# Expert tiles of 128 rows in one main and one place tile for each expert, with foreign weights gathered straight into the slot

### Which function is being tuned?

```python
p_grp = softmax(hf @ w_rg + b_rg);  p_top, g_idx = top_k(p_grp, 1)      # one of 4 groups
le_sel = (hf @ w_re + b_re)[group g_idx]                                # 8 experts in it
ev, ei = top_k(le_sel, 2);  ew = softmax(ev) * p_top                    # two experts a token
for e in range(32):                                                     # D 1024, D_EXPERT 512
    hid = silu(hf @ w1[e]) * (hf @ w3[e])
    out = out + combine[:, e:e + 1] * (hid @ w2[e])
```

### What was edited?

Every expert gets two tiles of 128 rows: a main tile (its first 128 rows) and a place tile, which takes its next 128 rows or, if the expert has no more than 128, a block of 128 rows of another expert that has over 256. That makes 64 tiles, in the order main 0, main 1, place 0, main 2, place 1, ... There are five weight slots, one for each expert in turn. After the gate and up product of a main tile, four indirect gathers (and two more after its down product) are issued over the slot; they read f32 and write bf16, and move rows only where the place takes a foreign block. The staging buffers and the casts on ScalarE and VectorE are gone. An expert's f32 load is in three parts. Experts 2, 3 and 4 are loaded in the routing stage. Eight buffers hold gathered token rows (three of twice the size before), and gate and up products go to two PSUM buffers of half the size. The combining stage reads its rows into weight slots.

```diff
-NJ = 48
-NB = 4
+NJ = 2 * NE
+NL = 3 * NE
+NB = 5
+NXE = 8
+NYO = 4
-QROW = WROW // 4
+GROW = WROW // 6
+TILES = [(0, 0)] + [t for e in range(1, NE) for t in ((e, 0), (e - 1, 1))] + [(NE - 1, 1)]
+MAIN = {e: j for j, (e, kind) in enumerate(TILES) if kind == 0}
+PLACE = {e: j for j, (e, kind) in enumerate(TILES) if kind == 1}
...
+def load_w(pool, d, m, e, part):
+    w = slice(part * 8 * DE, (part + 1) * 8 * DE)
+    pool.dma_start(out=m.wsl[e % NB][:, w], in_=d.I["w123"][e * 128:(e + 1) * 128, w]).then_inc((m.w13_ld if part < 2 else m.w2_ld)[e % NB], 16)
...
+def rt_sp(sp, d, c, m):
+    sp.wait_ge(c.wb_st, 32 * NCOPY)
+    load_copied(sp, d, m, 3, 0)
+    load_copied(sp, d, m, 3, 1)
...
-    load_w(pool, d, m, 3)
-    load_w2(pool, d, m, 3)
-    gather_wf(pool, d, m, 0)
-    gather_wf(pool, d, m, 1)
+    for e in (2, 4):
+        for part in range(3):
+            load_w(pool, d, m, e, part)
...
+def refill(pool, d, m, e, q):
+    pool.indirect_dma_start(out=m.wsl[e % NB][:, q * GROW:(q + 1) * GROW], out_offset=None, in_=d.I["w123"].rearrange("r (q n) -> (r q) n", q=6),
+                            in_offset=bass.IndirectOffsetOnAxis(ap=m.wrow_i[:, q, e:e + 1], axis=0), bounds_check=m.w_bound, oob_is_err=False).then_inc((m.f13_ld if q < 4 else m.f2_ld)[e % NB], 16)
...
 def moe_pool(pool, d, c, t, m):
+    for j in range(NJ + 2):
+        if 1 <= j and j + NXE - 1 < NJ:
+            pool.wait_ge(t.tp_ready, 2 * j)
+            gather_x(pool, d, m, j + NXE - 1)
+        if 1 <= j <= NJ:
+            e = slot_next(j - 1)
+            if e is not None and not copied(e):
+                load_w(pool, d, m, e, 1)
+        if j < NJ:
+            e, kind = TILES[j]
+            pool.wait_ge(t.gu_ready, j + 1)
+            if kind == 0:
+                for q in range(4):
+                    refill(pool, d, m, e, q)
+            e = slot_next(j)
+            if e is not None and not copied(e):
+                load_w(pool, d, m, e, 0)
+        if 1 <= j <= NJ:
+            e, kind = TILES[j - 1]
+            pool.wait_ge(t.dn_ready, 2 * j)
+            if kind == 0:
+                for q in range(4, 6):
+                    refill(pool, d, m, e, q)
+            pool.wait_ge(t.yo_lo, j)
+            pool.wait_ge(t.yo_hi, j)
+            scatter_y(pool, d, t, m, j - 1)
+        if 2 <= j:
+            e = slot_next(j - 2)
+            if e is not None and not copied(e):
+                load_w(pool, d, m, e, 2)
...
 def moe_pe(pe, d, c, t, m):
     moe_T_pe(pe, c, t, m, 0)
     for j in range(NJ):
+        e, kind = TILES[j]
+        w = m.wsl[e % NB]
+        if kind == 1:
+            pe.wait_ge(m.f13_ld[e % NB], 64 * (e // NB + 1))
...
-                    ins = pe.matmul(t.gup[:, n, x * 256:(x + 1) * 256], w[:, x * 4096 + k * DE + n * 128:x * 4096 + k * DE + (n + 1) * 128], t.xT[j % 2][:, k, :], start=(k == 0), stop=(k == 7))
+                    ins = pe.matmul(t.gup[j % 2][:, n, x, :], w[:, x * 4096 + k * DE + n * 128:x * 4096 + k * DE + (n + 1) * 128], t.xT[j % 2][:, k, :], start=(k == 0), stop=(k == 7))
```

More of the change, by code:

```diff
@@ L411, in inp_pe, with copied @@
                 ins.then_inc(t.mp_ready, 1)
-def copied(j):
-    return j >= 3 and j % 3 == 1
+def copied(e):
+    return e >= 3 and e % 2 == 1
 def cast_halves(pool, d, c, a, b):
@@ L1071, in store_n2, with same_loads @@
     sp.dma_start(out=d.n2_scr[j * 128:j * 128 + R, :], in_=t.n2b[j % 3][0:R, :]).then_inc(t.n2_st[j % 3], 16)
[L1074 to L1088, removed]
+def load_w(pool, d, m, e, part):
+    w = slice(part * 8 * DE, (part + 1) * 8 * DE)
+    pool.dma_start(out=m.wsl[e % NB][:, w], in_=d.I["w123"][e * 128:(e + 1) * 128, w]).then_inc((m.w13_ld if part < 2 else m.w2_ld)[e % NB], 16)
+def same_loads(e):
+    return len([i for i in range(e % NB, e + 1, NB) if copied(i) == copied(e)])
 def out_pool(pool, d, c, t, m):
@@ L1336, in rt_dve @@
     dve.wait_ge(own.sem, own.n)
-    dve.tensor_scalar(t.cnt[:], t.cnt[:], 127.5, 1.0 / 256, ALU.add, ALU.mult).then_inc(own.sem, own.up())
+    dve.tensor_scalar(t.cnt[:], t.cnt[:], 63.5, 1.0 / 128, ALU.add, ALU.mult).then_inc(own.sem, own.up())
     dve.wait_ge(own.sem, own.n)
@@ L1340, in rt_dve @@
     dve.wait_ge(own.sem, own.n)
-    dve.tensor_scalar(t.cnt[:], t.cnt[:], -1.0, 0.0, ALU.add, ALU.max).then_inc(own.sem, own.up())
+    dve.tensor_single_scalar(t.free[:], t.cnt[:], 1.5, ALU.is_lt).then_inc(own.sem, own.up())
+    dve.wait_ge(own.sem, own.n)
+    dve.tensor_scalar(t.cnt[:], t.cnt[:], -2.0, 0.0, ALU.add, ALU.max).then_inc(own.sem, own.up())
     dve.wait_ge(own.sem, own.n)
@@ L1346, in rt_dve @@
     dve.wait_ge(own.sem, own.n)
-    dve.tensor_scalar(t.eoff[:], t.eoff[:], 6.0, -2.0, ALU.mult, ALU.add).then_inc(own.sem, own.up())
+    dve.tensor_scalar(t.eoff[:], t.eoff[:], NJ - 2.0, None, ALU.add).then_inc(own.sem, own.up())
     dve.wait_ge(own.sem, own.n)
@@ L1369, in rt_dve @@
     dve.tensor_tensor(t.isz[:], t.isz[:], t.pk[:, 2, :, :], ALU.mult).then_inc(own.sem, own.up())
-    dve.tensor_tensor(col, col, t.q2[:], ALU.add).then_inc(own.sem, own.up())
+    dve.tensor_tensor(col, col, t.q[:], ALU.add).then_inc(own.sem, own.up())
     dve.wait_ge(own.sem, own.n)
@@ L1407, in rt_dve @@
     dve.wait_ge(own.sem, own.n)
-    dve.tensor_scalar(t.none[:], t.lst[:], 0.5, NOTOK, ALU.is_lt, ALU.mult).then_inc(own.sem, own.up())
-    dve.tensor_scalar(t.xr[:], t.lst[:], -1.5, 0.5, ALU.add, ALU.mult).then_inc(own.sem, own.up())
+    dve.tensor_tensor(t.le[:], t.fh[:], t.lst[:, NJ:NL].unsqueeze(1).to_broadcast(B32), ALU.mult).then_inc(own.sem, own.up())
+    dve.wait_ge(own.sem, own.n)
+    dve.tensor_reduce(t.et[:], t.le[:], AX.X, ALU.add).then_inc(own.sem, own.up())
+    dve.wait_ge(own.sem, own.n)
+    dve.tensor_tensor(t.lst[:, 1:NJ:2], t.lst[:, 1:NJ:2], t.et[:], ALU.add).then_inc(own.sem, own.up())
+    dve.wait_ge(own.sem, own.n)
+    lst = t.lst[:, 0:NJ]
+    dve.tensor_scalar(t.none[:], lst, 0.5, NOTOK, ALU.is_lt, ALU.mult).then_inc(own.sem, own.up())
+    dve.tensor_scalar(t.xr[:], lst, -1.5, 0.5, ALU.add, ALU.mult).then_inc(own.sem, own.up())
     dve.wait_ge(own.sem, own.n)
@@ L1441 @@
[L1441 to L1451, removed]
+    dve.scalar_tensor_tensor(m.yrow_i[:], lst, -1.0, t.none[:], ALU.add, ALU.add).then_inc(t.slots_ready, 1)
+    dve.tensor_tensor(t.le[:], t.cum[:].unsqueeze(1).to_broadcast(B32), t.fnum[:].unsqueeze(2).to_broadcast(B32), ALU.is_le).then_inc(own.sem, own.up())
@@ new lines, in rt_dve @@
+    dve.tensor_tensor(t.nw[:], t.fnum[:], t.cum[:, NE - 1:NE].to_broadcast([128, NE]), ALU.is_lt).then_inc(own.sem, own.up())
+    dve.wait_ge(own.sem, own.n)
+    dve.tensor_reduce(t.et[:], t.le[:], AX.X, ALU.add).then_inc(own.sem, own.up())
+    dve.wait_ge(own.sem, own.n)
+    dve.tensor_scalar(t.ra[:], t.et[:], 768.0, c.pcol[:, 0:1], ALU.mult, ALU.add).then_inc(own.sem, own.up())
+    dve.wait_ge(own.sem, own.n)
+    dve.tensor_tensor(t.ra[:], t.ra[:], t.nw[:], ALU.mult).then_inc(own.sem, own.up())
@@ new lines, in rt_dve @@
+    dve.wait_ge(own.sem, own.n)
+    for q in range(6):
+        dve.tensor_scalar(m.wrow_i[:, q, :], t.ra[:], NOROW + q, None, ALU.add)
+def refill(pool, d, m, e, q):
+    pool.indirect_dma_start(out=m.wsl[e % NB][:, q * GROW:(q + 1) * GROW], out_offset=None, in_=d.I["w123"].rearrange("r (q n) -> (r q) n", q=6),
+                            in_offset=bass.IndirectOffsetOnAxis(ap=m.wrow_i[:, q, e:e + 1], axis=0), bounds_check=m.w_bound, oob_is_err=False).then_inc((m.f13_ld if q < 4 else m.f2_ld)[e % NB], 16)
@@ L1454, in moe_sp, with slot_next @@
+def scatter_y(pool, d, t, m, j):
+    q = list_col(j)
+    pool.indirect_dma_start(out=d.ys_scr[:, :], out_offset=bass.IndirectOffsetOnAxis(ap=m.yrow_i[:, q:q + 1], axis=0),
+                            in_=t.yo[j % NYO][:], in_offset=None, bounds_check=m.y_bound, oob_is_err=False).then_inc(t.ys_st[j % NYO], 16)
+def slot_next(j):
+    e, kind = TILES[j]
+    return e + NB if kind == 1 and e + NB < NE else None
 def moe_sp(sp, act, d, c, t, m):
@@ L1465, in moe_sp @@
[L1465 to L1470, removed]
-def moe_pool(pool, d, c, t, m):
[L1474 to L1481, removed]
-            load_w(pool, d, m, j + NB)
-        if j + 4 < NJ:
-            pool.wait_ge(t.tp_ready, 2 * (j + 2))
-            gather_x(pool, d, m, j + 4)
-        if j % 3 > 0:
-            gather_next(pool, d, t, m, 4 * (j // 3) + j % 3 + 1)
-        if j >= 1:
-            moe_done_pool(pool, d, t, m, j - 1)
-    moe_done_pool(pool, d, t, m, NJ - 1)
-    for w in range(3):
-        pool.wait_ge(t.ys_st[w], 32 * len(range(w, NJ, 3)))
@@ new lines, in moe_sp @@
+        if e is not None and copied(e):
+            sp.wait_ge(t.gu_ready, j + 1)
+            load_copied(sp, d, m, e, 0)
+            sp.wait_ge(t.dn_ready, 2 * (j + 1))
+            load_copied(sp, d, m, e, 1)
+    for i in range(NT):
+        if i in (3, 9, 15):
+            sp.wait_ge(t.dn_ready, 2 * (PLACE[27 + (i - 3) // 6] + 1))
```

(109 more changed lines are left out.)

146 lines of the change are left out of this document (52 added, 94 removed).

### What did one profiled run look like?

How to read it: one execution, slowest core, us unless ns; L and a number is a source line. 1 busy time by engine, 2 the same in 40 slices (tenths; PEclk the granted TensorE clock), 3 DMA queues, 4 the chain that set the end, 5 groups by cost and what they waited for, 6 DMA issues and landing times. The chain is left out here.

```text
span 1653.9 us, 23690 instructions; the slowest of 8 cores (1616.3 to 1653.9 us)
## 1 busy us (share of the span) xinstructions
PE 1226.2 (74%) x8386; PEld 764.6 (46%) x8386; DVE 776.6 (47%) x1090; ACT 572.8 (35%) x860; POOL 461.4 (28%) x418
## 2 busy tenths in 40 slices
PE   6489699971353266658961769999999999989476
PEld 2134344441342122226641646676767666766132
DVE  1355224433989832447767223334343433333365
ACT  1144253442222222424460323334343433434232
POOL 0010010002539801300001334445544444442000
PEclk9689899985576568779965889999999999999787
DMA  9955499996599999569943798788889998885585
GB/s 177 208 109 95 88 103 114 113 106 107 63 114 104 115 112 112 89 185 253 249 108 91 262 269 201 181 216 192 211 221 248 230 225 213 222 213 205 177 288 200
DMA packets 67612, 280.75 MB, mean 170 GB/s; under 512 B 30668, under 2 KB 31436, under 8 KB 52775
## 3 DMA queue, kind: packets, MB, share of 16 engines
q0 software_dynamic: 39840, 157.66, 58.6%
q1 hardware_dynamic: 27274, 120.80, 21.7%
q10 hardware_dynamic: 384, 0.79, 0.2%
HBM read 462.20 MB, written 120.75 MB: 352 GB/s over the span
## 5 line engine op out<-in xcount | busy, mean ns | idle before, releaser
L1612 PE MATMUL p_gup<-s_xT,s_wsl 128*128 128x256 bf16 x3072 | 349.3, 275 | 2.5 <-DVE s_xT L1583 2.5
L1612 PEld LDWEIGHTS p_gup<-s_xT,s_wsl 128*128 128x128 bf16 x3072 | 303.6, 99 | 52.1 <-issue 5.5
L1635 PE MATMUL p_dnp<-s_wsl,s_hid 128*128 128x512 bf16 x768 | 192.0, 388 | 43.3 <-ACT s_yo L1541 42.6
L1563 DVE TENSOR_TENSOR s_hid<-p_gup,s_sgs 128x512 bf16<-128x512 f32 x96 | 66.4, 691 | 211.9 <-ACT s_sgs L1528 208.7
L1635 PEld LDWEIGHTS p_dnp<-s_wsl,s_hid 128*128 128x128 bf16 x768 | 68.3, 98 | 144.4 <-issue 87.4
L1235 POOL DMA_INDIRECT s_w_out_b<-n_scr,s_xrow_i x96 | 100.0, 1041 | 97.3 <-PE p_tpx L1592 65.6
L1528 ACT ACTIVATE s_sgs<-p_gup 128x512 f32<-128x512 f32 x96 | 57.2, 596 | 190.2 <-PE p_gup L1612 190.1
L1437 POOL DMA_INDIRECT ys_scr<-s_yo,s_yrow_i x96 | 97.9, 1020 | 88.9 <-DVE s_yo L1576 68.4
L561 PE MATMUL p_cps<-s_gluB,s_diag 128*128 128x512 bf16 x496 | 110.9, 385 | 12.4 <-DVE s_diag L539 12.4
L1506 ACT CAST s_wsl<-s_wf 128x1280 bf16<-128x1280 f32 x64 | 80.4, 1256 | 114.1 <-DMA s_wf<-w,s_wrow_i 107.1
L1514 DVE CAST s_wsl<-s_wf 128x1792 bf16<-128x1792 f32 x64 | 69.5, 1086 | 87.8 <-DMA s_wf<-w,s_wrow_i 87.8
(11 more groups left out here) (349 smaller groups left out, 1858.7 us busy)
## 6 DMA issues: line engine op xcount, KB each, us to landing
wb_scr<-w POOLq DMA_DIRECT2D x30, 1536.0 KB, 114.5
s_wsl<-w POOLq DMA_DIRECT2D x17, 2048.0 KB, 17.2
s_wsl<-wb_scr SPq DMA_DIRECT2D x15, 2048.0 KB, 11.5
s_wsl<-w POOLq DMA_DIRECT2D x17, 1024.0 KB, 15.5
s_gG<-ys_scr SPq DMA_DIRECT2D x16, 1024.0 KB, 8.0
s_wsl<-wb_scr SPq DMA_DIRECT2D x15, 1024.0 KB, 6.2
s_wa<-w_ada POOLq DMA_DIRECT2D x10, 1024.0 KB, 14.5
s_xt<-x_all SPq DMA_DIRECT2D x16, 512.0 KB, 26.2
```

The source lines that it names most:

```text
L1563: dve.tensor_tensor(t.hid[j % 2][:, 2 * q:2 * q + 2, :], t.gup[:, 2 * q:2 * q + 2, 256:512], t.sgs[:, 2 * q:2 * q + 2, :], ALU.mult).then_ ...
L1612: ins = pe.matmul(t.gup[:, n, x * 256:(x + 1) * 256], w[:, x * 4096 + k * DE + n * 128:x * 4096 + k * DE + (n + 1) * 128], t.xT[j % 2][:, ...
L1635: ins = pe.matmul(t.dnp[h][:], t.hid[j % 2][:, k, s * 128:(s + 1) * 128], w[:, W13 + k * D + h * 512:W13 + k * D + (h + 1) * 512], start=( ...
```

### What were the times without the change?

| | us |
|---|---|
| three runs | 1649.31, 1655.16, 1690.32 |
| median | 1655.16 |
| span of the profiled execution, slowest core (7) | 1653.9 |
| spans of the eight cores | 1616.3 to 1653.9 |
| PE busy in the span | 1226.2 (74%) |
| DVE / ACT / POOL busy | 776.6 / 572.8 / 461.4 |
| software DMA queue q0, packets' time as share of 16 engines | 58.6% |
| HBM read / written by the core | 462.20 MB / 120.75 MB |

### What was expected?

The DMA engines were to bound the expert stage: some 540 us over 0.94, about 575 us, plus 5 to 10 us for lower clock, foreign blocks and list building; some 45 us less, so 1612 us, range 1560 to 1685.

### What happened to the run time?

Run time went up by 1.2%.

The changed kernel takes 1676.07 us (median of 4 runs, 1672.03 to 1683.07) against 1659.19 us before, a ratio of 1.012 with a 95% interval of [1.0077, 1.0163]: slower by 1.2%, and clear of noise. Every ratio here leaves out runs in which one die (cores 0 to 3 or cores 4 to 7) was slowed at a lower granted clock and runs over 1.5% above the kernel's fastest, while a median is over all its runs. The spans of the cores show at once that this is two results in one. Columns: core, span, mean granted clock of TensorE.

The account below looks back on a forecast made before the run.

Parts of the forecast that it names:

- TensorE needs 156 us less, if its 128-column matmuls keep the pace of the transposes (67 ns): Expert stage: TensorE's work falls from 593 to 437 us, or to 568 us at 99 ns for each gate and up matmul.
- the sum: Expert stage: TensorE at 437 us, some 540 us of DMA time over a 0.94 share, about 575 us, plus 5 to 10.
- The DMA engines become the limit, at about 575 us: Expert stage: some 540 us of DMA time at a share of 0.94 bounds it, as 32 experts' weights must still come.
- The stage loses some 45 us: Expert stage gets some 45 us shorter, from about 620 us, while the stages before and behind stay.
- 192 gather instructions over the slots put about the same back: Expert stage: with more foreign blocks they add about the 40 us of DMA time that two experts' earlier loading takes out.
- More foreign blocks, 32 us each: Expert stage: one block for each 128 rows, 32 us each, part of what puts about 40 us of DMA time back.
- The way to the other side: Gathers wait behind f32 loads: two or three us at 32 places, 20 at foreign blocks; about 1700 us; over 2% slower: 0.21.
- the rival's way: Kernel slower, at about 1700 us, through place tiles waiting for gathers; chance of slower by over 2%: 0.21.
- its DMA term: Expert stage: some 540 us of DMA time, from about 0.87 of 620 us, with about 40 us out and back.
- its stage before: Expert stage of the kernel before the change, taken as 620 us for the DMA time.

### Why was the prediction wrong?

I forecast 1612 us, faster by 2.8%, and it is 1676 us, slower by 1.2%, within the stated range but on the other side. The main cause of the outcome: the change puts 192 gathers of weights, issued by GpSimd, into the expert stage in place of 64, and with so many of them TensorE's instruction queue stands still again and again on the four cores of one die. On these cores neighbouring instructions of the queue start 0.52 to 0.80 us apart, where 0.06 is their normal distance, some 115 to 150 times, 71 to 95 us in a stage of 590 to 629 us; the slowest core is one of these. It is shown from both sides. With the gathers left out the kernel takes 1581 us (ratio to before 0.955), these standstills fall to 12 to 21 us, and of stops between two weight loads of one product (stops inside a product, from 0.52 us up), which add up to 48 to 115 us on each core of that die, one of 0.5 us is left. With 192 gathers of 16 rows of 32 bytes put back, for which TensorE never waits, it takes 1694 us (ratio 1.022), with 92 to 107 us of such stops on each core of one die and none on the other.

Point by point:

- "TensorE needs 156 us less, if its 128-column matmuls keep the pace of the transposes (67 ns)". Right in kind, and better than the sum had it. In an undisturbed tile 64 weight loads take 3.59 us, 56 ns each, and a tile 5.93 us, so 64 tiles are 380 us, where the sum had 437. The Trainium skill ("TensorE: Matmul & The Clock Gate", section "Wait — 56ns, not 53.3ns?") gives 55.6 ns from start to start for back-to-back matmuls of 128 columns at the full clock. The trace agrees, with 56 ns.
- "The DMA engines become the limit, at about 575 us". Right in kind, with a size off: on the four cores without standstills the stage is 548 to 558 us with 495 to 523 us of packets, where the sum had 540 us. The same sum took 620 us for the stage before, which is 590 to 613 us on these cores, so that both were too long and the difference came out. Without the gathers the stage is 520 to 529 us on all cores, with a DMA share of 1.00 in its middle. The Trainium skill ("Trainium Kernel Development and Optimization", section "Key Constraints") says that DMAs issued from the SyncE, ScalarE and GpSimd queues all run on the same 16 DMA engines and interleave. The trace of the kernel without gathers agrees: in a stretch of 50 us with a DMA share of 1.00 weights are loaded both from SyncE's and from GpSimd's queue.
- "The stage loses some 45 us". Right on cores 4 to 7: from a mean of 596 to 551 us, and their slowest span is 1608.5 us. On cores 0 to 3 the mean rose from 597 to 611 us.
- The step that failed: "192 gather instructions over the slots put about the same back". I counted the gathers as DMA time only, together with the foreign blocks some 40 us. Their DMA time is indeed small (an empty packet takes 9 ns, so 24,576 of them over 16 engines are 14 us), and the wait for them is bounded (without any gathers the stage of core 6, which is on the undisturbed die, is 28 us shorter). What they cost beside that is the pauses of TensorE, 71 to 95 us on each core of one die, a term that the sum put at nothing. No row of the profile before shows such a price, as there the gathers were 64 and the standstills 2 to 3 us.
- "More foreign blocks, 32 us each" (blocks of 128 rows that go to another expert's place and need its weights fetched): there are three in all, one on core 3 and two on core 7, and before there were three overflow tiles on the same cores. Core 7 has 523 us of packets for 495 on core 6, and 11 us of waiting for its foreign weights ahead of a down product. So no more of them than before had to be fetched.
- The way to the other side that I gave, every place tile waiting for its gathers behind the f32 loads, at 1700 us: the wait exists (131 us on core 6) but is worth 28 us at most: without the gathers TensorE waits 101 us there for the scatters of earlier results, with the DMA engines as full. Issuing the gathers ahead of the loads left it at 128 us and the kernel at 1681 us. The time went the rival's way, for another reason.
- The changed kernel's slowest undisturbed core (1608.5 us) lies near the forecast of 1612 us. That is no proof of the sum: its DMA term and its stage before were both some 10 to 45 us too long, and the wait for the gathers wasn't in it.

What stays open: by what path a gather that GpSimd issues holds up TensorE's queue, and why only on one die. The number of packets doesn't set the size (12,000 in place of 30,000 small packets, and still 79 to 97 us), and TensorE's waits for the gathers, their writing to the weight slots and their cast aren't needed. Which part of a gather does it (its instruction, its 16 semaphore updates, the few packets that are left) isn't told apart. Nor is the count alone a full measure: with three gathers for six an expert, about 47 DMA instructions of GpSimd in 100 us, there were 22 to 40 us, and in the kernel before, with 46, there were 2 to 3.

A rival that no run touches is the recording of the profile. The die that stands still is also the die whose trace lacks records of DMA landings: the changed kernel's cores 0 to 3 have 7,108 to 7,521 of them and its cores 4 to 7 have 9,845 to 9,872; with the 192 gathers that move next to nothing it is 6,717 to 7,393 on cores 4 to 7 and 9,381 to 9,868 on the others. Missing records don't go with stops each time, as cores 0 to 3 of the kernel before lack some too (7,264 to 7,683 against 8,572 to 8,602) and have no stop inside a product. But every timed run here comes with spans and clocks of its cores, and what these kernels take with nothing recorded isn't known.

### What carries over to other kernels?

Count the indirect gathers on GpSimd as a cost of their own, by their number and not only by the bytes or rows that they move: in this kernel 192 of them, nearly all with every row out of bounds, made the difference between 1581 and 1676 us. Fewer and larger gathers for the same data were the better form here: three for an expert in place of six brought this kernel from 1676 to 1604 us, 3% below the kernel before (0.9704). When the spans of the cores fall apart by die, read a fast core and a slow core against each other before anything else; the page shows only the slowest, and here the fast die was the one that showed that the rest of the plan worked.

### What did the hardware show that I had not expected?

TensorE's queue can stand still in the middle of a product, between two weight loads with nothing between them, for 0.5 to 2.0 us in the changed kernel and up to 3.2 us in the kernel before with its gathers tripled, and it does so in series when GpSimd issues gathers often. In the changed kernel, on core 3, after 10 us with three DMA instructions of GpSimd such a stop was under way in 3% of the time, after 10 us with six in 22% and with eight in 36%; on core 7 of the kernel before with its gathers tripled, in 0.1% after four, 24% after six and 66% after seven. These shares go together with the number; they don't show by themselves which causes which. It strikes the four cores of one die and leaves the other die alone, with the same program and the same counts: cores 0 to 3 in the changed kernel, with three gathers for an expert, and with the gathers ahead of the loads; cores 4 to 7 with gathers of 16 rows, with the gathers of the kernel before tripled, and with gathers that move next to nothing. These last three ran on other chips, but no kernel that has such stops was profiled on two of the chips, so it isn't shown that the chip decides which die it is. On the die that is left alone, core 0 in that last run issued 66 such instructions in 100 us and had no stop inside a product. And a gather takes GpSimd 0.89 us with 16 rows and 0.99 us with 128: an eighth of the rows saves a tenth of its time there.
